# Decoder block on eight cores: V of two head pairs projected together, 256 columns a matmul

### What does this kernel compute?

```python
h = rmsnorm(x, norm_g)                         # 1024 features
proj = einsum('bsd,dn->bsn', h, w_in)          # 10240 columns: u, v, gate | q/k/v of 3 patterns | gates
ya = gmlp_sgu(u, v) * silu(a_gate)
# 3 patterns (window, dilation): (128, 1), (512, 4), (2048, 16); 8 heads of 64
for p in range(3):
    q, k = rmsnorm(qkv[:, :, p, 0]), rmsnorm(qkv[:, :, p, 1])
    # per residue of the dilation, blocks of 128 queries attend to their own and the previous block of keys
    o[p], lse[p] = dilated_window(q, k, qkv[:, :, p, 2])
yb = sum_p softmax_p(lse) * o[p]
yb = (yb * silu(b_gate)) @ w_ob
out = x + (sigmoid(g_a) * (ya @ w_oa) + sigmoid(g_b) * yb) @ w_out
```

### What was edited?

V of head pairs 2n and 2n+1 is projected together: the two weight tiles stand side by side, and one matmul streams 256 columns. The steps go pattern by pattern over two pairs, V is made in the even steps for the odd ones as well, and it lives in a ring of 32 blocks (16 places of two) instead of a fixed place for each block. A block's two heads and its ones take 192 columns instead of 256. To make room, the ring of squares goes from 4 tiles to 2 and that of exponentials from 4 to 3, some tiles are moved, and the ranks of the scheduler (`LATE`, `SPARE`, the rate of the merge gates) are set anew.

```diff
-NSQ, NLR, NE = 4, 2, 4
+NSQ, NLR, NE = 2, 2, 3
-STEPS = ((0, 0), (0, 1), (1, 0), (1, 1), (0, 2), (1, 2)) + tuple((hp, p) for hp in (2, 3) for p in range(3))
+STEPS = tuple((2 * pair + n, p) for pair in range(2) for p in range(3) for n in range(2))
+V_GROUPS = (9, 10, 16)
+V_BASE = tuple(sum(V_GROUPS[i % 3] for i in range(n)) % 16 for n in range(6))
...
 # weights_of
-            self.step_w[s] = [self.load(f"l{n}", "w_in", c + 512 * j, 2 * j + s % 2, late=late + 0.1 * j, pace=pace[j]) for j, n in enumerate("qkv")]
+            self.step_w[s] = [self.load(f"l{n}", "w_in", c + 512 * j, 2 * j + s % 2, late=late + 0.1 * j, pace=pace[j]) for j, n in enumerate("qk")]
+            if s % 2 == 0:
+                self.step_w[s] += [self.load("lv", "w_in", c + 1024 + 128 * n, 4 + n, late=late + 0.2, pace=pace[2]) for n in range(2)]
...
 # v_tile
-        v = self.op("v", "T", 0.45 * len(blocks), 0, ((load.kind, load.i + 1), ("hT", tokens), ("pv", before)), take=1, spare=1,
+        v = self.op("v", "T", 0.86 * len(blocks), 0, ((last.kind, last.i + 1), ("hT", tokens), ("pv", before)), take=1, spare=1,
...
+    def v_place(self, s, g):
+
+        return (V_BASE[s // 2] + g) % 16
...
 # step
-        vs = [lambda b0=b0: self.v_tile(s, b0, blocks[b0:b0 + 4]) for b0 in range(0, len(blocks), 4)]
+        vs = [lambda b0=b0: self.v_tile(s, b0, blocks[b0:b0 + 2]) for b0 in range(0, len(blocks), 2)] if s % 2 == 0 else []
...
-        rest, nv = [], 0
+        nv = 0 if s % 2 or s == 0 else 16 - V_GROUPS[(s // 2 - 1) % 3]
+        self.v_early, rest = vs[:nv], []
...
 # order_of_work
-    rate = N_GATES / 262
+    rate = N_GATES / 300
...
-    o.credit = 1
...
-            nq, after = o.step(n + 1, 2, 3)
+            nq, after = o.step(n + 1, 1, 4)
...
+            for i, task in enumerate(o.v_early):
+                mixed.insert((i + 1) * len(mixed) // (len(o.v_early) + 1), task)
...
 # place
-        self.wr, base = m.ring("wr", NW, [128, 8, 128], BF16, off)
+        self.wr, off = m.ring("wr", 4, [128, 8, 128], BF16, off)
+        self.wv, off = m.at("wv", [128, 2, 8, 128], BF16, off)
+        more, base = m.ring("wr", NW - 6, [128, 8, 128], BF16, off)
+        self.wr += [self.wv[:, 0], self.wv[:, 1]] + more
-        self.Vaug, off = m.at("Vaug", [128, 32, 2, 128], BF16, off)
+        self.Vaug, off = m.at("Vaug", [128, 32, 2, 192], BF16, off)
...
 # TensorE, kind "v"
-                        ins = tn.matmul(ps[:, bi * 128:(bi + 1) * 128], src[:, kc, ssl(first + r, 128, d)], w[:, kc, :],
+                        ins = tn.matmul(ps[:, bi * 256:(bi + 1) * 256], src[:, kc, ssl(first + r, 128, d)], self.wv[:, :, kc, :],
                                         start=(kc == 0), stop=(kc == 7))
...
 # TensorE, kind "pv"
-                            ins = tn.matmul(po[:, c0:c0 + 128], self.Vaug[:, blk, h, :], E[:, h, bi, pc, :], start=(pc == 0),
+                            ins = tn.matmul(po[:, c0:c0 + 128], self.Vaug[:, 2 * o.v_place(one.step, blk // 2) + blk % 2, one.hp % 2, 64 * h:64 * h + 128], E[:, h, bi, pc, :], start=(pc == 0),
...
 # VectorE, kind "vc"
-                dst = bass.AP(self.Vaug, one.g * 4 * 256, [v_aug, [256, nb], [192, 2], [1, 64]])
-                ve.tensor_copy(dst, ps[:, 0:nb * 128].rearrange("p (b h e) -> p b h e", b=nb, h=2)).then_inc(S["v_ok"], 1)
+                dst = bass.AP(self.Vaug, o.v_place(one.step, one.g) * 2 * 384, [v_aug, [192, 2 * nb], [128, 2], [1, 64]])
+                ve.tensor_copy(dst, ps[:, 0:nb * 256].rearrange("p (b h e) -> p b h e", b=2 * nb, h=2)).then_inc(S["v_ok"], 1)
```

More of the change, by code:

```diff
@@ L103, in __init__ @@
         self.qn_of = {}
-        self.pairs_of_step, self.pairs_of_group, self.v_of_group = {}, {}, {}
+        self.pairs_of_step, self.used_by, self.v_of_group = {}, {}, {}
         self.qk_of_step = {}
@@ L188, in v_tile @@
         d = PATTERNS[p][1]
-        g = b0 // 4
+        g = b0 // 2
         i = self.count("v")
-        w = self.step_w[s][2]
-        load = self.loads[w][0]
+        loads = self.step_w[s][2:]
+        last = self.loads[loads[1]][0]
         spans = [(cb == 0, T - 128 * d if cb == 0 else 128 * d * (cb - 1)) for r, cb in blocks]
         tokens = max(self.chunks_in(halo, t, t + 128 * d) for halo, t in spans)
-        before = max([m for (s2, g2), m in self.pairs_of_group.items() if g2 == g and s2 < s], default=0)
-        v = self.op("v", "T", 0.45 * len(blocks), 0, ((load.kind, load.i + 1), ("hT", tokens), ("pv", before)), take=1, spare=1,
+        before = self.used_by.get(self.v_place(s, g), 0)
+        v = self.op("v", "T", 0.86 * len(blocks), 0, ((last.kind, last.i + 1), ("hT", tokens), ("pv", before)), take=1, spare=1,
                     hp=hp, p=p, step=s, g=g, blocks=tuple(blocks))
-        self.uses(v, (w,))
-        self.op("vc", "V", 0.7 if len(blocks) > 1 else 0.3, 0.1, (("v", i + 1), ("pv", before), ("va", 1)), src=v, gives=True, step=s, g=g,
+        self.uses(v, loads)
+        self.op("vc", "V", 0.7 if len(blocks) > 1 else 0.4, 0.1, (("v", i + 1), ("pv", before), ("va", 1)), src=v, gives=True, step=s, g=g,
                 blocks=tuple(blocks), after=before)
-        self.v_of_group[s, g] = i + 1
+        self.v_of_group[s, g] = self.v_of_group[s + 1, g] = i + 1
+    def v_place(self, s, g):
+        return (V_BASE[s // 2] + g) % 16
     def tiles_needed(self, s, pair):
@@ L226, in att @@
         where = dict(hp=hp, p=p, step=s, blocks=tuple(pair))
-        groups = {(r * (nbo + 1) + c + pc) // 4 for r, c in pair for pc in range(2)}
+        groups = {(r * (nbo + 1) + c + pc) // 2 for r, c in pair for pc in range(2)}
         tiles = self.tiles_needed(s, pair)
@@ L242, in att @@
         for g in groups:
-            self.pairs_of_group[s, g] = m + 1
+            self.used_by[self.v_place(s, g)] = m + 1
     def step(self, s, lag_qk, lag_att):
@@ L256, in step @@
         blocks = [(r, cb) for r in range(d) for cb in range(nbo + 1)]
-        vs = [lambda b0=b0: self.v_tile(s, b0, blocks[b0:b0 + 4]) for b0 in range(0, len(blocks), 4)]
+        vs = [lambda b0=b0: self.v_tile(s, b0, blocks[b0:b0 + 2]) for b0 in range(0, len(blocks), 2)] if s % 2 == 0 else []
         queries = [(r, cc) for r in range(d) for cc in range(nbo)]
-        rest, nv = [], 0
+        nv = 0 if s % 2 or s == 0 else 16 - V_GROUPS[(s // 2 - 1) % 3]
+        self.v_early, rest = vs[:nv], []
         for q0 in range(0, len(queries), 2):
             pair = queries[q0:q0 + 2]
-            need = max(r * (nbo + 1) + cc + 1 for r, cc in pair) // 4
+            need = max(r * (nbo + 1) + cc + 1 for r, cc in pair) // 2
             while nv < len(vs) and nv <= need:
@@ L278, in fin @@
         self.uses(bg, (self.fin_w[hp],))
-        self.op("ez", "A", 0.63, 0.1, (("bg", k + 1), ("yb", k + 1 - NTY)), src=bg, **where)
+        self.op("ez", "A", 0.63, 0.1, (("bg", k + 1), ("tp", 2 * NCH), ("yb", k + 1 - NTY)), src=bg, **where)
         self.op("fw", "V", 1.4, 0.2, (("ez", k + 1), ("ac", self.pairs_of_step[STEP_OF[hp, 2]])), **where)
@@ L446 @@
 PATIENCE = 0
-LATE = {"a1": 1.8, "ac": -1.8, "bg": 8.4, "bn": -6.4, "ev0": -3.2, "ev1": 6.9, "ex": -3.8, "ez": 5.6,
[3 rows of a table removed]
-SPARE = {"a1": 0, "bg": 2, "fo": 0, "gp": 1, "qk": 0, "sc": 1, "sp": 2, "tp": 1, "ug": 0, "v": 0}
+LATE = {"a1": 6, "ac": -6.4, "bg": 7.4, "bn": -7.8, "ev0": -9.6, "ev1": 3.4, "ex": -2.5, "ez": 14.1,
+        "fl": -11.8, "fw": 3.9, "gea": -15.1, "gev": 14.5, "gp": 0.5, "mk": 10, "norm": 8.5, "pv": -1.2,
+        "qn": 4, "rs": 4, "sc": -0.7, "sp": 6.9, "sq": 1.9, "ss": -0.3, "tp": -4.1, "v": 5.4, "vc": -1.6,
+        "vg": 9.7, "yb": -0.1}
+SPARE = {"a1": 0, "bg": 1, "fo": 0, "gp": 0, "qk": 1, "sc": 2, "sp": 2, "tp": 0, "ug": 2, "v": 0}
 TABLE = {"rs": "exp", "ex": "exp", "ez": "exp", "fl": "exp", "vg": "gelu", "gu": "gelu", "th": "gelu"}
@@ L676, in place @@
         ty0 = off
-        self.ty, off = m.ring("ty", NTY, [128, 512], F32, off)
         self.gs, off = m.ring("gs", NGS, [128, 512], F32, off)
         self.E, off = m.ring("E", NE, [128, 2, 2, 2, 128], BF16, off)
+        self.junk, off = m.at("junk", [128, D], BF16, off)
+        self.gbc, off = m.at("gbc", [128, D], F32, off)
         wb, off = m.ring("wr_b", 1, [128, 8, 128], BF16, off)
         self.wr = self.wr + wb
-        self.gbc, off = m.at("gbc", [128, D], F32, off)
-        self.junk, off = m.at("junk", [128, D], BF16, off)
+        self.ty, _ = m.ring("ty", NTY, [128, 512], F32, off)
         self.hb, off = m.ring("hb", NHB, [128, D], BF16, off)
@@ L702, in place @@
         self.cst, off = m.at("cst", [128, 8, 128], F32, off)
-        self.gu, off = m.ring("gu", 2, [128, 512], F32, off)
+        self.gu, end = m.ring("gu", 2, [128, 512], F32, q0 + 65536)
+        assert end <= a0
         self.t2, off = m.ring("t2", 2, [128, 512], F32, off)
@@ L793, in pool_program @@
             if kind == "va":
-                gp.memset(bass.AP(self.Vaug, 64, [list(self.Vaug[:].ap[0]), [256, 32], [1, 128]]), 1.0).then_inc(S["va_set"], 1)
```

(11 more changed lines are left out.)

### Where does the old version spend its time?

How to read it: one execution, slowest core, us unless ns; L and a number is a source line. 1 busy time by engine, 2 the same in 40 slices (tenths; PEclk the granted TensorE clock), 3 DMA queues, 4 the chain that set the end, 5 groups by cost and what they waited for, 6 DMA issues and landing times.

```text
span 944.4 us, 20538 instructions; the slowest of 8 cores (939.1 to 944.4 us)
## 1 busy us (share of the span) xinstructions
PE 905.7 (96%) x7160; PEld 522.4 (55%) x7264; DVE 634.7 (67%) x924; ACT 505.5 (54%) x875; POOL 180.7 (19%) x240
## 2 busy tenths in 40 slices
PE   2799999999999999999999999999999999999998
PEld 1445666656666666566756684454444444444443
DVE  4667878766665878875779887898778633333343
ACT  4568876666665757766577846854333322222100
POOL 5631211000000000000001000114444434333200
PEclk9899999999999999999999999999999999999999
DMA  9897531311212122211102722011212396532297
GB/s 252 209 224 193 130 95 35 60 43 35 46 24 58 23 55 38 47 25 34 24 13 32 105 48 33 1 44 25 45 26 38 61 203 119 118 85 67 81 303 263
DMA packets 34324, 79.34 MB, mean 84 GB/s; under 512 B 3888, under 2 KB 5040, under 8 KB 34224
## 3 DMA queue, kind: packets, MB, share of 16 engines
q0 software_dynamic: 15216, 26.61, 19.2%
q1 hardware_dynamic: 16560, 43.00, 14.3%
q10 hardware_dynamic: 2448, 8.40, 3.3%
HBM read 87.83 MB, written 16.78 MB: 111 GB/s over the span
## 4 chain that ended last, share of the span: by engine, by line
PE 91%; DMA 4%; issue 2%; DVE 1%; POOL 1%; ACT 1%; SPq 0%; POOLq 0%; DVEq 0%; ACTq 0%
PE pb L907 21%; PE pb L1014 15%; PE pb L925 13%; PE pb L1000 12%; PE pb L961 9%; PE pb L1022 6%; PE pb L981 5%; PE pb L952 5%; PE pb L937 3%; PE pb L913 2%; DMA xt<-xh 2%; DMA xt<-xo 1%; DMA wr<-w_in 1%; PE pb L898 1%; PE pb L991 1%
## 5 line engine op out<-in xcount | busy, mean ns | idle before, releaser
L907 PE MATMUL pb<-hTo,wr 128*128 128x512 bf16 x733 | 177.7, 382 | 5.8 <-issue 1.9
L1065 ACT ACTIVATE E<-pb 128x512 bf16<-128x512 f32 x192 | 102.6, 596 | 30.1 <-PE pb L937 29.5
L819 POOL DMA_DIRECT2D wr<-w_in x68 | 37.6, 554 | 411.2 <-PE pb L907 225.8
L907 PEld LDWEIGHTS pb<-hTo,wr 128*128 128x128 bf16 x768 | 71.4, 98 | 80.6 <-issue 4.0
L1000 PE MATMUL pb<-hTo,wr 128*128 128x512 bf16 x501 | 110.3, 379 | 0.6
L925 PE MATMUL pb<-wr,hTo 128*128 128x128 bf16 x1536 | 107.4, 222 | 0.0
L1050 ACT ACTIVATE sq<-pb 128x512 bf16<-128x512 f32 (+1 forms) x120 | 70.3, 586 | 61.6 <-PE pb L907 60.9
L925 PEld LDWEIGHTS pb<-wr,hTo 128*128 128x128 bf16 x1536 | 97.5, 120 | 4.4
L1057 ACT ACTIVATE lr<-pb,cf 128x512 f32<-128x512 f32 (+1 forms) x120 | 81.0, 675 | 32.2 <-PE pb L913 16.5
L1000 PEld LDWEIGHTS pb<-hTo,wr 128*128 128x128 bf16 x512 | 49.9, 98 | 59.5
L1173 DVE TENSOR_TENSOR E<-E,cbf 128x512 bf16<-128x512 bf16 x192 | 72.3, 422 | 13.7 <-ACT E L1065 12.7
(11 more groups left out here) (88 smaller groups left out, 1353.8 us busy)
## 6 DMA issues: line engine op xcount, KB each, us to landing
wr<-w_in POOLq DMA_DIRECT2D x68, 256.0 KB, 4.7
xt<-xo SPq DMA_DIRECT2D x16, 512.0 KB, 8.8
xt<-xh SPq DMA_DIRECT2D x16, 512.0 KB, 5.0
gl<-gates SPq DMA_DIRECT2D x32, 256.0 KB, 3.6
xf<-xo ACTq DMA_DIRECT2D x16, 512.0 KB, 5.8
out<-ot SPq DMA_DIRECT2D x16, 512.0 KB, 5.4
gates<-gs SPq DMA_DIRECT2D x24, 256.0 KB, 2.2
gates<-early SPq DMA_DIRECT2D x8, 256.0 KB, 15.0
```

What stands on the lines that cost most here:

```text
L907: ins = tn.matmul(ps[:, 0:one.n], w[:, kc, :], src[:, kc, one.t0:one.t0 + one.n], start=(kc == 0), stop=(kc == 7))
L1065: sc.activation(self.E[i % NE][:, h].rearrange("p b c q -> p (b c q)"), self.bank[one.src.banks[h][1]][:], AF.Exp, scale=8.0).then_inc(S[" ...
```

### How fast was the old version?

| | |
|---|---|
| median of 3 runs | 944.74 us (944.69 to 946.33) |
| profiled execution | 945.44 us, span of its slowest core 944.4 us |
| cores | 939.1 to 944.4 us, TensorE clock 0.995 to 1.000 |
| TensorE matmul busy | 905.7 us (96%), 7160 instructions |
| TensorE weight load busy | 522.4 us (55%), 7264 instructions |
| VectorE, ScalarE, GpSimd busy | 634.7, 505.5, 180.7 us |

### Faster or slower?

New time over old: 1.0092, so slower.

The change is slower: 953.42 us (median of 4 runs, 952.59 to 955.57) against 944.72 us, a ratio of 1.0092 with a 95% interval of 1.0072 to 1.0112, or 8.7 us. Each later time is the median of a kernel's undisturbed runs, and each ratio is of these to the undisturbed runs of the kernel before on the same chip; a few runs above 985 us were disturbed and stand in neither.

The account below looks back on a forecast made before the run. TensorE, busy 905.7 of 944.4 us, was taken to set the end; 5 us saved on V less 1 us for rings, V weights and the last step gave 940.7 us, 8 times in 10 between 935.5 and 946.

Parts of the forecast that it names:

- The saving on V: V projection in attention: half as many matmuls and weight loads, same columns; 3.5 to 7.5 us saved, 5 taken.
- the chain of waits: Profile rows giving the V line 13.5% of the span, 127.5 us for 276 blocks: the upper cost of V.
- The single row it started from: TensorE from 484.37 to 486.16 us: 32 V matmuls of 128 columns, 0.447 us a block, 123.5 us for 276 blocks.
- the strided weight loads of V are already hidden: V projection: its strided weight loads cost no time, so the saving is 3.5 to 7.5 us, not half.
- The smaller rings: Attention pairs: if three exponential tiles make TensorE wait 0.1 us before each of 96, 9.6 us lost, about 949 us.
- the step that failed: Losses set against the saving: smaller rings, V weights for two pairs, last attention step without V; 1 us together.
- the two V weights that must both have landed: Before the first V: weights for two head pairs must both be there; part of the 1 us of losses.
- a last step without V: Last attention step: no V to fill TensorE while VectorE is busy 54.95 of 60 us nearby; part of 1 us.
- The stretch that the prediction read for VectorE's load: Busy-time rows from which it took VectorE as busy 54.95 of 60 us near the last attention step.

### Why was the prediction wrong?

The forecast was 940.7 us, with 935.5 to 946 us as the range and a gain as the likely outcome. The kernel took 953.42 us.

**Main cause.** The order of steps that the wide V needs, pattern by pattern over two head pairs, finishes head pair 2 in the last step but one. Its accumulator is the place into which the next stage's 2 MB of weights (`Wv`, for the gMLP's v projection) are loaded, so that load goes out at 566.9 us and not at 518.5 us. The last V starts at 542.4 us instead of 563.2 us, and the projection that should follow it has no weights yet. So TensorE runs out of work at the end of attention: it is busy 47.99 us between 540 and 600 us where it was 59.84, and its mean granted clock from 560 to 590 us is 0.83 where it was 1.00. With only the load of `Wv` and the wait for it left out (the projection streams resident tokens instead), the change took 948.75 us, a ratio of 1.0032 for 1.0092. With the projection also ordered early, among the last attention pairs, it took 941.05 us, 0.9947. That last kernel holds the gMLP's v in bf16; the change with this alone took 955.53 us, 1.0102, the same within the intervals. From 1.0102 to 0.9947 are 14.6 us, give or take some 2.6 us by the two intervals: this is what late `Wv` cost here, through the wait, the clock behind it and the order around it. No kernel that really loads `Wv` in time was made, and the run has 2 MB less to move.

The late load and the empty last step belong together, and the runs don't price them apart. With the order of steps alone changed in the kernel before, V in the last step as it was, the time rose by 2.5%, to 969.13 us, so V there does not prevent the loss; but that run also held other gMLP tiles back, and its size is not the change's. With `Wv` really loaded at 542.9 us, into another place, and the early order, the time was 948.5 us, 1.0031: still too late for a TensorE whose V had ended.

**The saving on V: near the forecast, but mostly by a cause that it ruled out.** The prediction read 0.447 us a block from one stretch and 127.5 us from the chain of waits, expected 3.5 to 7.5 us back and took 5. It was 6.6 us by the chain of waits (120.9 us after) and 8.7 us by the blocks. The single row it started from was not typical: in the pattern with dilation 16 a block mostly took 0.49 to 0.50 us, and there the weight load itself is slow, as these rows of the kernel before show (weight loads and matmuls of the V line between 535 and 564 us; duration min/median/max in ns, first and last start):

```profile
L925 PEld LDWEIGHTS pb<-wr,hTh x128: 143/147/175, 541.1 to 562.6; 128*128 128x128 bf16 x128
L925 PE MATMUL pb<-wr,hTh x128: 219/226/288, 541.1 to 562.7; 128*128 128x128 bf16 x128
```

So the prediction's sentence that the strided weight loads of V are already hidden was true for the smaller strides and false for the 128 blocks of that pattern. By blocks, 148 at 0.447 and 128 at 0.495 us make 129.5 us, and 138 wide ones at 0.875 us make 120.8 us. Of these 8.7 us, some 6 (128 blocks at 0.048 us) are the slow loads, and the gain at the rate of its own row would have been under 3 us. That the range covered 6.6 us is owed to the chain of waits, which holds the slow blocks, and in that sense to luck. The Trainium skill, page "TensorE: Matmul & The Clock Gate", section "Back-to-back issue gap", gives the distance of isolated matmuls at the full clock as columns / 2.4 GHz + 2.5 ns, and a longer one, about 81 ns at 128 columns, for a stream of weight loads and matmuls. By the first, an estimate is 55.8 ns for 128 columns and 109.2 ns for 256. These streams follow it where the load is quick (1.79 us for 32, 55.9 ns each) and for the wide ones (0.875 us for 8, 109 ns), not where it is slow (0.495 us for 8, 62 ns); 81 ns fits none of them.

**The smaller rings: about right, and not the danger.** Fewer buffers (two tiles of squares for four, three of exponentials for four) were the prediction's strongest way to a slower kernel, by 0.1 us ahead of each attention pair, 9.6 us in all. Alone in the kernel before they cost about 1.2 us (ratio 1.0013).

**The end of attention: the step that failed.** The prediction put the rings, the two V weights that must both have landed and a last step without V together at 1 us. For the V weights this holds: no wait of TensorE for them is listed in the trace after. A last step without V is no loss where other work is ready: with no V in it and `Wv`'s projection free to run, TensorE was busy 57.42 of 60 us. What the step left out is that the new order moves head pair 2's gated outputs, and that the load of the next stage's weights hangs on them. This stood in the code (the load waits for the twelfth output) and in the trace before, where GpSimd's load of `Wv` is released by `ybT` at 518.5 us, has landed whole at about 537 us (18.1 us after its later issue) and is used first at 563.2 us. The slack was some 26 us, and the new order sends the load 48.4 us later. The stretch that the prediction read for VectorE's load, 590 to 650 us, says nothing of it.

**The sum.** 6.6 to 8.7 us saved, 14.6 us lost to the late weights and 1.2 us to the rings make 7.1 to 9.2 us slower; 8.7 us were measured. The terms are known to within some 3 us, so the closeness is in part luck. The moved tiles and the new ranks of the scheduler were not run alone. But the run with the early projection and no load, which has them, is 5.0 us below the kernel before, where the saving less the rings would be 5.4 to 7.5 us, so little is left for them.

### What carries over to other kernels?

When the order of stages changes, look for loads that wait for a buffer of an earlier stage, and read from the trace how long they had landed before their first use: that slack is what a new order spends first. A step that lacks work of its own need be no loss if the next stage's weights are there, so the place of these weights in memory counts. Here, 2 MB moved to a place that came free 24 us earlier were still too late, with 11.5 and 19.4 us to landing. The list of work is fixed in advance here, so a late load costs twice: in the wait, and in all the work that the order keeps behind it.

### What did the hardware show that was not expected?

The weight load of 128 tokens with a stride of 16 took 147 ns (median), against 98 ns for the neighbouring columns of the q and k projections. V's loads at the smaller strides took up to 116 ns, as between 484 and 500 us:

```profile
L907 PEld LDWEIGHTS pb<-hTo,wr 128*128 128x128 bf16 x768 | 71.4, 98 | 80.6 <-issue 4.0
...
L925 PEld LDWEIGHTS pb<-wr,hTh x8: 111/113/116, 497.9 to 498.3; 128*128 128x128 bf16 x8
```

Two matmuls of 128 columns, at 55.9 ns each, take 112 ns. Behind loads of up to 116 ns the distance of matmuls stayed at 55.9 ns; behind the loads of 147 ns it was 62 ns. With 256 columns it was 109 ns in that pattern too, and nothing of the slow load was left to see.

A few microseconds without work cost more than themselves. In the changed kernel TensorE stood idle for 2.85 us, and the mean granted clock of the next 3.5 us (567.0 to 570.5 us) was 0.55. After the next idle time, of 4.15 us, eight matmuls of 512 columns took 3.57 us instead of 1.89. Where `Wv` was moved, the granted clock between 563.3 and 568.0 us was 0.50, the lower of its two levels of 1.2 and 2.4 GHz, after an idle stretch of 4.92 us:

```profile
558.00:563.30 5.30, 0.38 (x8) 0.14 (x5) 1.26 (x4) 4.66 (x6) 0.00 (x0) 0.82 1.09 185
563.30:568.00 4.70, 4.70 (x21) 2.47 (x22) 0.17 (x1) 1.04 (x1) 0.00 (x0) 0.50 0.77 144
```

In the Trainium skill, page "TensorE: Matmul & The Clock Gate", Part 1, these two levels are said to be the only ones that activity sets, and the rows agree: 0.50 over a stretch that lies within one level, and values between only where a stretch spans both.
